# Power families on VectorE, a block-diagonal lag operand, joined re/im state steps, a new order of the state stage, and the residual one row ahead at the end

**Profile.** How to read it: one execution, slowest core, us unless ns; L and a number is a source line. 1 busy time by engine, 2 the same in 40 slices (tenths; PEclk the granted TensorE clock), 3 DMA queues, 4 the chain that set the end, 5 groups by cost and what they waited for, 6 DMA issues and landing times.

```text
span 663.9 us, 10563 instructions; the slowest of 8 cores (659.9 to 663.9 us)
## 1 busy us (share of the span) xinstructions
PE 530.3 (80%) x3808; PEld 332.7 (50%) x3808; DVE 459.5 (69%) x596; ACT 321.5 (48%) x406; POOL 85.4 (13%) x106
## 2 busy tenths in 40 slices
PE   0111883999995988987989999689999999999882
PEld 0001553685663555554656555346666666543331
DVE  2599980818998866999899998766444444446654
ACT  1533668204553458987899997931111011044232
POOL 3195010001000000111112102101002100000000
PEclk9999976969997989999999999789999999999997
DMA  8422385003963513221212221105522930026623
GB/s 212 127 79 67 130 182 128 1 2 48 168 138 48 119 56 51 32 34 16 33 17 33 33 41 20 20 9 155 125 41 36 154 75 22 33 96 253 220 113 111
DMA packets 26466, 54.43 MB, mean 82 GB/s; under 512 B 3792, under 2 KB 11120, under 8 KB 26416
## 3 DMA queue, kind: packets, MB, share of 16 engines
q0 software_dynamic: 10048, 17.35, 17.9%
q1 hardware_dynamic: 15648, 35.82, 17.2%
q10 hardware_dynamic: 720, 0.60, 0.4%
HBM read 57.43 MB, written 13.14 MB: 106 GB/s over the span
## 4 chain that ended last, share of the span: by engine, by line
PE 45%; DVE 25%; issue 15%; ACT 11%; DMA 3%; DVEq 1%; ACTq 0%
PE slot L601 22%; PE slot L741 9%; DVE R L1191 5%; PE slot L732 4%; PE slot L635 3%; DVE R L1230 3%; ACT ybz_w L919 3%; DMA glu_w<-s5c_h 3%; DVE R L1222 2%; DVE R L1213 2%; DVE R L1267 2%; DVE R L927 2%; PE slot L751 1%; DVE small L927 1%; PE slot L656 1%
## 5 line engine op out<-in xcount | busy, mean ns | idle before, releaser
L601 PE MATMUL slot<-hT,ring 128*128 128x352 bf16 x1536 | 251.9, 322 | 23.3 <-ACT R L903 7.9
L601 PEld LDWEIGHTS slot<-hT,ring 128*128 128x128 bf16 x1536 | 152.0, 100 | 113.9 <-issue 29.8
L1191 DVE SCALAR_TENSOR_TENSOR R<-slot,fvec,R 128x704 f32<-128x704 f32 (+1 forms) x72 | 67.8, 951 | 12.5 <-ACT R L866 4.8
L910 ACT ACTIVATE R<-slot 128x704 bf16<-128x704 f32 x24 | 18.2, 757 | 116.3 <-PE slot L601 116.3
L751 PE MATMUL slot<-R 128*128 128x512 bf16 (+1 forms) x272 | 60.8, 379 | 8.1 <-DVE R L1267 5.0
L635 PE MATMUL slot<-hT,ring 128*128 128x356 bf16 (+2 forms) x384 | 62.3, 316 | 0.4 <-DVE R L1191 0.4
L741 PE MATMUL slot<-ybz_w,ring 128*128 128x352 bf16 x384 | 61.2, 312 | 0.0
L616 PE MATMUL slot<-identp,R 128*128 128x128 bf16 (+1 forms) x136 | 11.9, 248 | 59.6 <-DVE R L950 59.5
L1292 POOL DMA_DIRECT2D ring<-w_in_h x40 | 21.3, 537 | 276.4 <-PE slot L601 151.9
L1250 DVE SCALAR_TENSOR_TENSOR R<-R,slot 128x352 f32<-128x352 bf16 x48 | 22.8, 517 | 38.4 <-PE slot L732 38.4
L635 PEld LDWEIGHTS slot<-hT,ring 128*128 128x128 bf16 x384 | 37.9, 99 | 21.6 <-issue 1.0
(11 more groups left out here) (175 smaller groups left out, 752.9 us busy)
## 6 DMA issues: line engine op xcount, KB each, us to landing
R<-x_all SPq DMA_DIRECT2D x25, 512.0 KB, 3.7
ring<-w_in_h POOLq DMA_DIRECT2D x40, 256.0 KB, 4.6
y_all<-R SPq DMA_DIRECT2D x9, 512.0 KB, 2.7
d_u<-R SPq DMA_DIRECT2D x3, 704.0 KB, 9.8
R<-d_u SPq DMA_DIRECT2D x24, 88.0 KB, 3.0
d_y<-R SPq DMA_DIRECT2D x3, 704.0 KB, 3.2
R<-d_y SPq DMA_DIRECT2D x24, 88.0 KB, 5.2
ring<-w_pb_h POOLq DMA_DIRECT2D x8, 256.0 KB, 3.7
```

The source lines that it names most:

```text
L601: m = e.matmul(out[:, 512 * h:512 * h + HB], lhsT=w[:, kk, :], rhs=hT[:, kk, t0:t0 + HB], start=kk == 0, stop=kk == 7)
L1191: e.scalar_tensor_tensor(out=o, in0=tap_in(("ub", k, v), v, w), scalar=cw[w], in1=o, op0=ALU.mult, op1=ALU.add).then_inc(s_cv, 1)
```

**Starting point.**

| | before |
|---|---|
| time, median of 3 runs | 668.59 us (668.58 to 669.04) |
| span of the profiled execution, slowest core | 663.9 us (cores: 659.9 to 663.9) |
| TensorE matmul busy | 530.3 us (80%) |
| VectorE busy | 459.5 us (69%) |
| ScalarE busy | 321.5 us (48%) |
| GpSimd busy | 85.4 us (13%) |
| mean granted TensorE clock, slowest core | 0.951 |

**Reference program.**

```python
def hybrid_layer(x, ...):
    h = rmsnorm(x, ln_g)
    u_a, z_a, u_b, z_b, g_a, g_b = jnp.split(h @ w_in, cuts, axis=-1)   # 512, 512, 4 x 1024 columns
    y_a, s5_new = s5_mixer(u_a, ...)     # complex diagonal recurrence, 32 groups x 64 states; Re(C h) + D u
    y_a = jax.nn.gelu(y_a)
    y_a = y_a * jax.nn.sigmoid(y_a @ w_glu + b_glu)
    p_a = (y_a * jax.nn.silu(z_a)) @ w_pa
    xc, conv_new = causal_conv(u_b, conv_buf, conv_w, conv_b)
    y_b, lru_new = rglru(xc, ...)        # h = a_t h + g_t, width 1024
    p_b = (y_b * jax.nn.silu(z_b)) @ w_pb
    m = jax.nn.sigmoid(g_a) * p_a + jax.nn.sigmoid(g_b) * p_b
    return x + m @ w_out, s5_new, lru_new, conv_new
# the final output is rmsnorm(x + m @ w_out, final_gain)
```

**Modification.**

- The family Cc2 is computed by VectorE in place of GpSimd; GpSimd gets the polynomial for clam in its place. The rows 0 to 5 are normalised ahead of the first family, and the families alternate with the later rows.
- x has eight row buffers in place of four; ScalarE's squares are stages of their own in the plan ("sq"); the small parameters come in one load, c2 comes later and in another queue, and the weights wait for the second row block.
- "kv" multiplies with a block-diagonal operand of full depth (32 matmuls of 128 rows and 32 columns, where there were 128 of 64 rows and 16 columns).
- In a state step the real and imaginary halves lie side by side, so that one operation over both takes the place of two.
- The stages "bct", "kv", "za" and "toep" stand elsewhere in the plan.
- At the end, VectorE adds the residual of row k + 1 before it waits for the scale of row k. The number of row slots, NXR = 12, is the same in both kernels.

The diff, cut to its core:

```diff
 def plan(who="pe"):
 
     for p in range(3):
+        if p == 1:
+            yield "sq", 2, 0
         yield "norm", p, 0
     yield "ua", 0, 0
-    yield "ua", 1, 0
+    yield "sq", 3, 0
+    for i in range(1, 4):
+        yield "ua", i, 0
+    yield "shin", 0, 0
+    yield "bct", 0, 0
+    yield "bct", 1, 0
     yield "norm", 3, 1
-    yield "ua", 2, 0
-    yield "ua", 3, 0
-    yield "shin", 0, 0
+    yield "sq", 4, 0
+    yield "bct", 2, 0
+    yield "bct", 3, 0
     yield "norm", 4, 1
+    yield "sq", 5, 0
+    yield "kv", 0, 0
+    yield "za", 0, 0
     yield "norm", 5, 1
+    yield "sq", 6, 0
     yield "ua", 0, 1
     yield "ua", 1, 1
-    yield "norm", 6, 2
+    yield "sq", 7, 0
     yield "ua", 2, 1
     yield "ua", 3, 1
     yield "shin", 0, 1
+    yield "norm", 6, 2
+    yield "sq", 8, 0
+    yield "tab", 0, 0
+    yield "za", 1, 0
     yield "norm", 7, 2
-    for q in range(4):
-        yield "bct", q, 0
+    yield "za", 2, 0
     yield "norm", 8, 2
     yield "z", 0, 0
-    for u in range(2):
+    for i in range(4):
+        yield "ua", i, 2
+    yield "shin", 0, 2
+    for q in range(4):
+        yield "toep", q, 0
+    yield "z", 1, 0
+    yield "za", 3, 0
+    for u in range(1, 3):
         for i in range(4):
             yield "za", i, u
-    yield "kv", 0, 0
-    yield "z", 1, 0
-    yield "ua", 0, 2
-    yield "ua", 1, 2
-    for q in range(4):
-        yield "toep", q, 0
-    yield "ua", 2, 2
-    yield "ua", 3, 2
-    yield "shin", 0, 2
     yield "z", 0, 1
...
-    xt = [R[:, 2816 + 1024 * i:2816 + 1024 * i + 1024] for i in range(4)]
+    xt = [R[:, off + 1024 * i:off + 1024 * i + 1024] for off in (2816, T_end) for i in range(4)]
...
-        for b in range(2, NBLK):
+        for b in range(2, 6):
+            xload(b)
+        e.wait_ge(s_xl[3], 16)
+        for b in range(6, NBLK):
...
             elif stage == "kv":
-                psv = bank_cd((stage, k, u, 0)).rearrange("p (w x) -> p w x", w=2)
+                psv = bank_cd((stage, k, u, 0))[:, 0:512].rearrange("p (w g x) -> p w g x", w=2, g=16)
                 e.wait_ge(s_nc, 1)
                 for gp in range(16):
-                    for w in range(2):
-                        h = slice(64 * w, 64 * w + 64)
-                        o = psv[:, w, 16 * gp:16 * gp + 16]
-                        e.matmul(o, lhsT=Gz[0][h, gp, :, :].rearrange("p a b -> p (a b)"), rhs=c2[h, 0, gp, :], start=True, stop=False)
-                        m = e.matmul(o, lhsT=Gz[1][h, gp, :, :].rearrange("p a b -> p (a b)"), rhs=ncim[h, gp, :], start=False, stop=True)
+                    for r in range(2):
+                        m = e.matmul(psv[:, :, gp, :], lhsT=Gz[r][:, gp, :, :].rearrange("p a b -> p (a b)"), rhs=cbd[:, r, gp, :], start=r == 0, stop=r == 1)
...
-                                m = e.matmul(psv[64 * w:64 * w + 64, gl // 2, gl % 2, r, :], lhsT=BcT[:, gp, r, 64 * w:64 * w + 64],
+                                m = e.matmul(psv[64 * w:64 * w + 64, r, gl, :], lhsT=BcT[:, gp, r, 64 * w:64 * w + 64],
...
-        e.dma_start(out=prm, in_=s5prm_h).then_inc(s_par, 16)
-        e.dma_start(out=kvec, in_=kvec_h).then_inc(s_par, 16)
-        e.dma_start(out=fvec, in_=fvec_h).then_inc(s_fvl, 16)
+        e.dma_start(out=par, in_=par_h).then_inc(s_par, 16)
         e.dma_start(out=b2, in_=s5b_h).then_inc(s_small, 16)
-        e.dma_start(out=c2, in_=s5c_h).then_inc(s_small, 16)
...
-        e.wait_ge(s_small, 32)
-        e.activation(out=ncim, in_=c2[:, 1, :, :], func=AF.Identity, scale=-1.0).then_inc(s_nc, 1)
         squares(0)
         e.wait_ge(s_fr, 1)
         e.activation(out=PS_, in_=FRK, func=AF.Sin, scale=TWO_PI).then_inc(s_hs, 1)
         e.activation(out=pHS, in_=FRK, func=AF.Sin, scale=TWO_PI / 2).then_inc(s_hs, 1)
-        roots(0)
         squares(1)
-        roots(1)
...
             elif stage == "bct":
                 if k == 0:
-                    e.wait_ge(s_ch, 1)
+                    e.wait_ge(s_cbd, 16)
+                    e.activation(out=cbd[:, 1, :, :], in_=cbd[:, 1, :, :], func=AF.Identity, scale=-1.0).then_inc(s_nc, 1)
...
+        def residual(b):
+            m, _ = rows_of(b)
+            X = xr[b % NXR][0:m, :]
+            e.wait_ge(s_xr[b % NXR], 16 * (b // NXR + 1))
+            e.wait_ge(s_f, front["out", b, 0] + 1)
+            e.scalar_tensor_tensor(out=X, in0=fs(("out", b, 0))[0:m, :], scalar=0.5, in1=X, op0=ALU.mult, op1=ALU.add).then_inc(s_ra, 1)
...
         cp(FRK8, FRK[:, :, K8])
+        norm(0)
+        norm(1)
         tt(nr, lam_re, lam_re, ALU.mult)
         tt(t2, lam_im, lam_im, ALU.mult)
         tt(den, nr, t2, ALU.add)
         c.put(c.ready().reciprocal(out=den, in_=den))
...
-        tt(zv, zv, xv, ALU.mult)
-        tt(z2, zv, zv, ALU.mult)
-        ts(pv, z2, 1.0 / 11, ALU.mult, 1.0 / 9, ALU.add)
-        for cst in (1.0 / 7, 1.0 / 5, 1.0 / 3, 1.0):
-            tt(pv, pv, z2, ALU.mult)
-            ts(pv, pv, cst, ALU.add)
...
         tt(PWre, MAG, PC, ALU.mult, to=s_pw)
-        norm(1)
+        norm(2)
+        norm(3)
...
+        ts(zv, xv, 2.0, ALU.add)
+        c.put(c.ready().reciprocal(out=zv, in_=zv), s_zv)
+        norm(4)
+        norm(5)
+        e.wait_ge(s_small, 16)
...
         tt(Bim, Bim, tb, ALU.add)
-        norm(5)
-        e.wait_ge(s_mid, 96)
-        tt(CHT, bc_last(FRK8, NC), bc_mid(cvec, 16), ALU.mult)
-        norm(6)
-        cp(cNI, CHT)
-        cp(FRC, cNI)
-        norm(7)
-        tt(FRC, CHT, FRC, ALU.subtract, to=s_ch)
-        for half in range(2):
-            norm(8 + 4 * half)
+
+        def inputs(half):
             for r, G in enumerate(family(half, KZ, Bre, Bim)):
                 m = c.ready().tensor_tensor(out=flat(Gz[r][:, G]), in0=flat(TA), in1=flat(TB), op=ALU.add if r else ALU.subtract)
                 if r:
@@ -1092,8 +1090,39 @@
                     c.prior = (s_gz, half + 1)
                 else:
                     c.put(m)
-                norm(9 + 4 * half + r)
-            norm(11 + 4 * half)
+
+        def outputs(half):
+            for r, G in enumerate(family(half, KC, c2[:, 0, :, :], c2[:, 1, :, :])):
+                if r == 0:
+                    m = c.ready().tensor_tensor(out=Cc2[:, G, 0, :], in0=flat(TA), in1=flat(TB), op=ALU.subtract)
+                else:
+                    m = c.ready().scalar_tensor_tensor(out=Cc2[:, G, 1, :], in0=flat(TA), scalar=-1.0, in1=flat(TB), op0=ALU.mult, op1=ALU.subtract)
+                m.then_inc(s_c2, 1)
+                c.prior = (s_c2, 2 * half + r + 1)
+
+        inputs(0)
+        norm(6)
+        norm(7)
+        inputs(1)
+        norm(8)
+        norm(9)
+        tt(CHT, bc_last(FRK8, NC), bc_mid(cvec, 16), ALU.mult)
+        cp(cNI, CHT)
+        cp(FRC, cNI)
+        tt(FRC, CHT, FRC, ALU.subtract, to=s_ch)
+        e.memset(R8T[:, :, 0:1], 0.0).then_inc(s_pad, 1)
+        norm(10)
+        norm(11)
+        e.wait_ge(s_cl, 16)
+        outputs(0)
+        e.wait_ge(s_s, side["kv", 0, 0, 0] + 1)
+        e.wait_ge(s_mid, 32)
+        e.tensor_tensor(out=Kv, in0=ss(("kv", 0, 0, 0))[:, 0:512], in1=dmask, op=ALU.add).then_inc(s_kv, 1)
+        norm(12)
+        norm(13)
+        outputs(1)
+        norm(14)
+        norm(15)
         norm(16)
...
-                    e.tensor_tensor(out=four(ZR), in0=psv[:, :, :, 0, :], in1=four(cc), op=ALU.mult)
-                    e.tensor_tensor(out=four(S1), in0=psv[:, :, :, 1, :], in1=four(cs), op=ALU.mult)
-                    e.tensor_tensor(out=four(ZI), in0=psv[:, :, :, 1, :], in1=four(cc), op=ALU.mult)
-                    e.tensor_tensor(out=four(S2), in0=psv[:, :, :, 0, :], in1=four(cs), op=ALU.mult).then_inc(s_zd, 1)
-                r8b = R8[:, G].unsqueeze(2).broadcast_to([128, 8, nf])
-                e.tensor_tensor(out=tmpR[:, :, 0:nf], in0=s5st[:, 0, G, 0:nf], in1=r8b, op=ALU.mult)
-                e.tensor_tensor(out=tmpI[:, :, 0:nf], in0=s5st[:, 1, G, 0:nf], in1=r8b, op=ALU.mult).then_inc(s_v, 1)
+                    e.tensor_tensor(out=ZP[:, :, cols], in0=psv, in1=both(CC[:, H, :]), op=ALU.mult)
+                    e.tensor_tensor(out=ZQ[:, :, cols], in0=psv, in1=both(CS[:, H, :]), op=ALU.mult).then_inc(s_zd, 1)
+                e.tensor_tensor(out=tmp[:, :, :, 0:nf], in0=s5st[:, :, G, 0:nf], in1=R8[:, G].unsqueeze(1).unsqueeze(3).broadcast_to([128, 2, 8, nf]), op=ALU.mult).then_inc(s_v, 1)
...
-                e.wait_ge(s_v, 5 * v + 2)
-                e.tensor_tensor_scan(out=fl(WR), data0=fl(r8), data1=fl(ZR), initial=0.0, op0=ALU.mult, op1=ALU.add).then_inc(s_v, 1)
-                e.tensor_tensor_scan(out=fl(WI), data0=fl(r8), data1=fl(ZI), initial=0.0, op0=ALU.mult, op1=ALU.add).then_inc(s_v, 1)
-                e.wait_ge(s_v, 5 * v + 4)
-                e.tensor_tensor(out=S2, in0=WI, in1=cs, op=ALU.mult)
-                e.tensor_tensor(out=S1, in0=WR, in1=cc, op=ALU.mult)
-                e.tensor_tensor(out=ZI, in0=WR, in1=cs, op=ALU.mult)
```

(131 more changed lines are left out.)

158 lines of the change are left out of this document (78 added, 80 removed).

**Outcome.** New time over old: 0.952, so faster.

The changed kernel takes 636.8 us (median of 4) against 668.8 us before; the ratio is 0.952, 95% interval 0.951 to 0.954: faster, and inside the range, but by 32 us and not by the 47 us forecast. The first part of its page: busy time and share of the span.

What follows compares the result with a forecast made beforehand. Two stretches, the front and the tail, were taken as not held by TensorE, with recurrence and merge untouched: 668.6 - 35 - 11 = 622.6 us. Predicted 622 us, 8 times in 10 between 609 and 638.

Steps and rivals of the forecast that it cites:

- 35 us from the front and the state stage: Before the recurrence: first projection 27 us earlier, shorter "kv", joined state steps, less VectorE's added family; 35 us in sum.
- The end stage: Output rows at the tail: 4.39 us each on VectorE; with the residual one row ahead TensorE's 3.47 us sets the pace, 11 us less.
- The front's cause: At 45 to 60 us GpSimd's and VectorE's families slow each other, delaying normalised rows; first squares also wait for s5c_h.
- kv falls from 128 to 32 matmul calls: State stage, where TensorE is busy 14.65 of 15 us: fewer "kv" matmul calls, a gain given no separate size.
- The joined state steps save about 1 us each: State stage: joined state steps save about 1 us each, counted within the 35 us.
- The rival: Rows 12 to 16 behind the second family and "kv" on VectorE starve TensorE, new loads late: 673 us; slower given 0.03.

**Why the prediction was right in direction and range, and 15 us too low.**

The prediction: 622 us, as 35 us from the front and the state stage and 11 us from the end stage. Measured: 636.8 us, 1 us inside the upper end of the range. The spans of the profiled executions put 12.8 us behind the last merge matmul and 16.1 us ahead of it.

**The main cause of the outcome** is two parts of the change, each of which brings its gain alone. Moving the second power family from GpSimd to VectorE, and nothing else, took the kernel to 646.6 us (ratio 0.970, 20 us). Adding the residual one row ahead, and nothing else, took it to 652.4 and 653.0 us (13 us by the spans, 15 by the times). The two sum to 33 to 35 us; the whole change brings 32. (They were not run together; the sum takes them as independent.) Up to the last merge matmul the family alone brings 18.9 us and the whole change 16.1, so everything else that the change does there costs about 3 us net as it was put together. The other parts (the row buffers, the loads, the places of the rows and stages, the lag operand, the joined halves) were not run alone.

**The end stage: right.** The step was that one row's chain (residual, square sum, root, reciprocal, scaling, 4.39 us) sets the pace, and TensorE's 3.47 us would in its place: 11 us. The row period fell to 3.45 us, and the stage is 12.8 us shorter. The sum counted 12 rows at 0.92 us; the remaining 1.8 us it left out.

**The front's cause: right.** The step was that GpSimd's and VectorE's families slow each other and hold up the rows. With GpSimd's family left out of the kernel before (644.9 us, ratio 0.966), VectorE's 128x16 operation took 0.17 us in place of 1.89, a row's scaling 1.28 in place of 3.09, and the first projection started at 47.30 us, not 65.56. The Trainium skill, page "SBUF — State Buffer", section "Who interferes with whom", states that a VectorE instruction with two SBUF inputs contends with a GpSimd instruction that reads SBUF; these operations are of that kind, and their rows agree. The other half of the step, that the first squares no longer wait for a load, came true as well: they began at 10.21 us in place of 20.58. The prediction put the first projection at 38 us, held by the row loads; it came at 31.95 us, and with the family moved alone at 46.20 us.

**"35 us from the front and the state stage": the step that failed.** It took the start of the first projection (27 us sooner, in fact 33.6) to be a gain that travels to the end, and added to it about 1 us for each of six joined state steps and something for "kv", less something for the added family, without a size for either. Of the 33.6 us, about 20 were left at the first state step (1.2 us by the time of its start, and some 19 us of stages done ahead), 12.0 at the sixth, where both kernels have done the same work, and 16.1 at the last merge matmul. The stages are run in one order on every engine, and two waits kept the start's gain from passing through:

- The load of the identity for the transposes of the input operand stood, in GpSimd's order, behind 18.6 us of small operations (25.98 to 44.58 us). TensorE waited 5.28 us for it. With the two loads ahead of them the kernel took 625 to 628 us, 10 us less.
- ScalarE's table stage (100.21 to 108.5 us) stood ahead of a copy that TensorE's ring of slots needed: 8.33 us idle. With that stage put where ScalarE had nothing to do, the kernel took 623.5 to 625 us, 12 us less.

Both together: 619.55 us, and the first state step at 95.45 us in place of 114.65. The last merge matmul then ends at 564.67 us, 33.0 us sooner than in the kernel before; the forecast was 35. So nearly all of it was there to be had, but the change as it stood left 17 us of it in its own order of work. That 33 comes so close to 35 is in part luck: the start was worth 6 us more than the 27 forecast, and the gains forecast for "kv" and the joined steps did not come (below).

The wait for the table is not even new. In the kernel before, TensorE stands idle for ScalarE's copy (it began at 110.33 us, right behind the table stage) ahead of the second half of the input operand. TensorE's timeline:

```profile
111.68 3.32 PE L646 MATMUL slot<-ident,ybz_w 128*128 128x128 f32 x16 [9.80 <-ACT R L840]
```

The table stage began at 102.10 us before and at 100.21 us after: it moved by 1.9 us while the start moved by 33.6, because in the new plan "bct", "kv" and the first "za" stand ahead of it, and the first state step moved by 1.2 us with it. The 9.80 us were in the trace and the new place was in the diff, so this could have been read ahead of the run.

A third cost may lie in the plan. One unit of za (9.6 us of TensorE's time) now stands between the second and the third state step, where TensorE is busy 24.27 of 24.63 us, and no longer between the fifth and the sixth, where only 3.3 us come back. No run moved it alone, so what it costs net is open.

**"kv falls from 128 to 32 matmul calls": wrong, and without gain.** The calls fall from 64 to 32; the profile lists each as two instructions, and the prediction (and the description of the change ahead of it) set instructions against calls. The stage did not get shorter: 11.5 us before, 13.8 us after. Busy time by engine in just that stage, of the kernel before, the changed one, and the one with both waits removed:

```profile
135.90:147.40 11.50, 11.50 (x129) 11.49 (x128) 0.00 (x0) 0.76 (x1) 0.00 (x0) 0.61 0.01 1
```

```profile
61.00:74.80 13.80, 13.80 (x67) 13.74 (x66) 12.55 (x13) 4.16 (x6) 2.68 (x4) 0.50 0.66 192
```

```profile
55.10:65.80 10.70, 10.70 (x68) 10.66 (x66) 8.94 (x10) 9.93 (x11) 1.89 (x2) 0.66 0.75 169
```

TensorE is busy without a break in all three, and the length goes with the granted clock (0.61, 0.50, 0.66 of full speed). At the half clock before, four instructions on half the rows take 0.427 us, so 128 take 13.7 us; after, 64 on all rows take 13.8 us. Half the instructions at twice the time each. The Trainium skill, page "TensorE: Matmul & The Clock Gate", Part 3, says that small matmuls in different row tiles of the array run concurrently; by that rule the 64-row pairs before already shared the time. The rows fit that, but they would fit a cost in proportion to the rows as well, and no run tells the two apart. The gain of a cheaper form of this stage was argued from a count and never had a duration behind it.

**"The joined state steps save about 1 us each": no.** On VectorE one step's work fell by 0.6 us (15.05 us from 164.61 to 179.66 before, 14.47 from 154.32 to 168.79 after), but from the start of the third step to that of the fourth it is 15.3 us before and, with the table stage moved, 15.3 us again (17.0 us in the changed kernel as it stood): VectorE waits for TensorE's matmuls of the next step. What the new order did bring is the way from the fifth step to the sixth, 19.7 us in place of 23.0, with the unit of za gone from it.

**The rival** (rows 12 to 16 late behind the second family, 673 us) did not come true. With both other waits gone, rows 14 and 15 came 2.5 us late for TensorE; in the changed kernel as it stood it was 0.46 us.

**What to carry to other kernels.**

Where GpSimd computes beside VectorE, read the duration of the same VectorE operation with and without it: here 20 us came from giving VectorE more work, because GpSimd's share cost it more than the share was worth. A start that comes 30 us earlier is worth only what the next in-order waits let through; before counting it, go down the other engines' order to the next meeting point and ask which load or table stands in a queue behind something slow, beginning with the waits that the trace of the kernel before already shows. And count a stage in microseconds of a row of its own, not in calls.

**What the runs showed of the hardware.**

GpSimd's tiny operations suffer from VectorE as well. In the changed kernel an operation on 128x8 elements took 0.20 to 0.41 us from 28.69 to 31.15 us, and 1.12 to 1.22 us from 31.71 to 38.31 us, after VectorE had begun, at 31.57 us, the first family's operations of 1.2 to 1.3 us. Each seems to wait out one of them: 20 small operations took 18.6 us. Their wait for VectorE is inferred from the two timelines; no run isolated it.

TensorE's granted clock fell from 2.4 to 1.2 GHz in the midst of unbroken work. In the lag stage of the kernel before, TensorE's timeline reads, with 19 us of bf16 projections ahead of it (116.75 to 135.9 us in the chain of waits):

```profile
138.14 0.40 PE L655 MATMUL slot<-glu_w,ybz_w 64*128 64x16 f32 x4
138.36 0.60 PE L656 MATMUL slot<-ncim,ybz_w 64*128 64x16 f32 x4
138.75 0.64 PE L655 MATMUL slot<-glu_w,ybz_w 64*128 64x16 f32 x4
```

The spacing of the groups goes from 0.22 to 0.43 us at 138.4 us, with no idle time before it; what TensorE did just before was 2.5 us of float32 matmuls 16 columns wide. (2.5 us at full speed and 9 us at half give the mean of 0.61 that the row of the lag stage shows.) The kernel before with GpSimd's family left out and the one with the family moved show the same fall, 2.5 us into this stage. Why it falls is not shown.

Idle times and a lower clock behind them came together, so removing a wait brought more than the wait. After the change the lag stage ran at 0.50 throughout, behind idle times of 5.28 and 4.53 us; with GpSimd's loads first, behind one of 4.30 us, it began 5.1 us sooner, took 10.70 us in place of 13.80 and ended 8.2 us sooner. With the table stage moved, 8.0 us of waiting gone and 1.8 us less in the next group (2.55 us in place of 4.33) put the first state step 9.6 us sooner. The way from the second state step to the third was then 23.0 us in place of 24.6 and from the third to the fourth 15.3 in place of 17.0, with the same matmuls at a granted clock of 1.00 in place of 0.93 and 0.90: at the recurrence the kernel was 12.7 us ahead.
